# Selecting a head's experts in nine pieces between the dot products, and head 0's first experts from a corner of 64 sums

## The edit

The selection for the next head is cut into nine pieces, one behind each of the dots 0 to 8 (2 to 10 in head 1), instead of four parts. Within it the two halves of the scores are handled side by side, so that one `settle` serves both, and the masks for the two index halves go to two tiles at once (`hits`, the second in `cand_rest`). For head 0 the first eight experts are taken from the 8 x 8 corner of the sums, whose eight best are also the eight best of all 256. The second round over the scores and the full 16 x 16 grid, with the corner's eight best replaced by a large negative number, follow behind the signal for the first eight (`whole_grid`).

```diff
--- before.py
+++ after.py
@@ -1474,55 +1474,90 @@
             band_out(1)
             dve.sem_inc(row_free, RING)
 
-            def top16(values, rest, top, ix):
-
-
+            def settled():
                 me.settle()
                 dve.sem_inc(dve_held, 1)
-                me.put(V.max(top[:, 0:8], values))
-                me.settle()
-                dve.sem_inc(dve_held, 1)
-                me.put(V.max_index(ix[:, 0:8], top[:, 0:8], values))
-                me.put(V.match_replace(rest, top[:, 0:8], values, -3.0e38))
-                me.settle()
-                dve.sem_inc(dve_held, 1)
-                me.put(V.max(top[:, 8:16], rest))
-                me.settle()
-                dve.sem_inc(dve_held, 1)
-                me.put(V.max_index(ix[:, 8:16], top[:, 8:16], rest))
-
-            def select(n, par, scores=(), part=range(4), loaded=False):
-
-                if 0 in part:
+
+            def selection(n, par, scores=()):
+
+                halves = [slice(a * P, (a + 1) * P) for a in range(2)]
+                hits = [hit[:], cand_rest[:].rearrange("p (i j) -> p i j", i=TOPK)]
+
+                def tops(eight, values):
+                    settled()
+                    for a in range(2):
+                        me.put(V.max(tk_top[:, a, 8 * eight:8 * eight + 8], values[:, halves[a]]))
+
+                def first_tops():
                     for bank, count in scores:
                         dve.wait_ge(mm_out[bank], count)
-                    if not loaded:
-                        me.put(V.tensor_copy(tk_work[:], peer_sc[:, ds(n, 1), :].rearrange("p a k -> p (a k)")))
-                for a in range(2):
-                    if a in part:
-                        top16(tk_work[:, a * P:(a + 1) * P], tk_rest[:, a * P:(a + 1) * P], tk_top[:, a, :], tk_ix[:, a, :])
-                if 2 in part:
-                    me.settle()
-                    me.put(V.tensor_copy(tk_ixf[:], tk_ix[:]))
+                    me.put(V.tensor_copy(tk_work[:], peer_sc[:, ds(n, 1), :].rearrange("p a k -> p (a k)")))
+                    tops(0, tk_work)
+
+                def first_numbers():
+                    settled()
+                    for a in range(2):
+                        me.put(V.max_index(tk_ix[:, a, 0:8], tk_top[:, a, 0:8], tk_work[:, halves[a]]))
+                        me.put(V.match_replace(tk_rest[:, halves[a]], tk_top[:, a, 0:8], tk_work[:, halves[a]], -3.0e38))
+
+                def second_numbers():
+                    settled()
+                    for a in range(2):
+                        me.put(V.max_index(tk_ix[:, a, 8:16], tk_top[:, a, 8:16], tk_rest[:, halves[a]]))
                     me.put(V.tensor_tensor(cand[:].rearrange("p (i j) -> p i j", i=TOPK), tk_top[:, 0, :].unsqueeze(2).to_broadcast([P, TOPK, TOPK]),
                                            tk_top[:, 1, :].unsqueeze(1).to_broadcast([P, TOPK, TOPK]), ALU.add))
-                    top16(cand[:], cand_rest[:], best[par][:], pos[:])
+
+                def first_best():
+                    settled()
+                    me.put(V.tensor_copy(tk_ixf[:], tk_ix[:]))
+                    me.put(V.max(best[par][:, 0:8], cand[:]))
+
+                def first_places():
+                    settled()
+                    me.put(V.max_index(pos[:, 0:8], best[par][:, 0:8], cand[:]))
+                    me.put(V.match_replace(cand_rest[:], best[par][:, 0:8], cand[:], -3.0e38))
+
+                def second_best():
+                    settled()
+                    me.put(V.max(best[par][:, 8:16], cand_rest[:]))
+                    V.tensor_scalar(neg_best[par][:], best[par][:, 0:1], -1.0, None, ALU.mult).then_inc(best_ready, 1)
+
+                def second_places():
+                    settled()
+                    me.put(V.max_index(pos[:, 8:16], best[par][:, 8:16], cand_rest[:]))
+                    settled()
+                    me.put(V.tensor_scalar(pos_ij[:, 0, :], pos[:], 4, None, ALU.logical_shift_right))
+                    me.put(V.tensor_scalar(pos_ij[:, 1, :], pos[:], TOPK - 1, None, ALU.bitwise_and))
+
+                def experts():
+                    settled()
+                    me.link(V.tensor_copy(pos_f[:], pos_ij[:]))
+                    for a in range(2):
+                        me.put(V.tensor_tensor(hits[a], iota16[:].unsqueeze(1).to_broadcast([P, TOPK, TOPK]),
+                                               pos_f[:, a, :].unsqueeze(2).to_broadcast([P, TOPK, TOPK]), ALU.is_equal))
                     me.settle()
-                    V.tensor_scalar(neg_best[par][:], best[par][:, 0:1], -1.0, None, ALU.mult).then_inc(best_ready, 1)
-                if 3 in part:
-                    experts_of(par, 0, TOPK)
-
-            def experts_of(par, lo, hi):
-
-                r, w = slice(lo, hi), hi - lo
-                me.put(V.tensor_scalar(pos_ij[:, 0, r], pos[:, r], 4, None, ALU.logical_shift_right))
-                me.link(V.tensor_scalar(pos_ij[:, 1, r], pos[:, r], TOPK - 1, None, ALU.bitwise_and))
+                    for a in range(2):
+                        me.put(V.tensor_tensor(hits[a], hits[a], tk_ixf[:, a, :].unsqueeze(1).to_broadcast([P, TOPK, TOPK]), ALU.mult))
+                    me.settle()
+                    for a in range(2):
+                        me.put(V.tensor_reduce(picked[:, a, :], hits[a], axis=AX.X, op=ALU.add))
+                    me.settle()
+                    me.link(V.scalar_tensor_tensor(out=eidx_f[:], in0=picked[:, 0, :], scalar=float(NKEYS), in1=picked[:, 1, :], op0=ALU.mult, op1=ALU.add))
+                    V.tensor_copy(expert[par][:], eidx_f[:]).then_inc(expert_ready, 1)
+
+                return (first_tops, first_numbers, lambda: tops(1, tk_rest), second_numbers, first_best, first_places, second_best, second_places, experts)
+
+            def experts_of(par, lo, hi, side=TOPK):
+
+                r, w, c = slice(lo, hi), hi - lo, slice(0, side)
+                me.put(V.tensor_scalar(pos_ij[:, 0, r], pos[:, r], 4 if side == TOPK else 3, None, ALU.logical_shift_right))
+                me.link(V.tensor_scalar(pos_ij[:, 1, r], pos[:, r], side - 1, None, ALU.bitwise_and))
                 me.link(V.tensor_copy(pos_f[:, :, r], pos_ij[:, :, r]))
                 for a in range(2):
-                    me.link(V.tensor_tensor(hit[:, r, :], iota16[:].unsqueeze(1).to_broadcast([P, w, TOPK]),
-                                            pos_f[:, a, r].unsqueeze(2).to_broadcast([P, w, TOPK]), ALU.is_equal))
-                    me.link(V.tensor_tensor(hit[:, r, :], hit[:, r, :], tk_ixf[:, a, :].unsqueeze(1).to_broadcast([P, w, TOPK]), ALU.mult))
-                    me.link(V.tensor_reduce(picked[:, a, r], hit[:, r, :], axis=AX.X, op=ALU.add))
+                    me.link(V.tensor_tensor(hit[:, r, c], iota16[:, c].unsqueeze(1).to_broadcast([P, w, side]),
+                                            pos_f[:, a, r].unsqueeze(2).to_broadcast([P, w, side]), ALU.is_equal))
+                    me.link(V.tensor_tensor(hit[:, r, c], hit[:, r, c], tk_ixf[:, a, c].unsqueeze(1).to_broadcast([P, w, side]), ALU.mult))
+                    me.link(V.tensor_reduce(picked[:, a, r], hit[:, r, c], axis=AX.X, op=ALU.add))
                 me.link(V.scalar_tensor_tensor(out=eidx_f[:, r], in0=picked[:, 0, r], scalar=float(NKEYS), in1=picked[:, 1, r], op0=ALU.mult, op1=ALU.add))
                 V.tensor_copy(expert[par][:, r], eidx_f[:, r]).then_inc(expert_ready, 1)
 
@@ -1542,30 +1577,45 @@
                     if eight == 0:
                         me.put(V.match_replace(tk_rest[:, halves[a]], tk_top[:, a, cols], values[:, halves[a]], -3.0e38))
 
+            EIGHT = TOPK // 2
+            corner, corner_rest = cand_rest[:, 0:EIGHT * EIGHT], cand_rest[:, EIGHT * EIGHT:2 * EIGHT * EIGHT]
+
+            def sums(out, n):
+                return V.tensor_tensor(out.rearrange("p (i j) -> p i j", i=n), tk_top[:, 0, 0:n].unsqueeze(2).to_broadcast([P, n, n]),
+                                       tk_top[:, 1, 0:n].unsqueeze(1).to_broadcast([P, n, n]), ALU.add)
+
             def first_eight():
 
                 me.settle()
-                me.put(V.tensor_copy(tk_ixf[:], tk_ix[:]))
-                me.put(V.tensor_tensor(cand[:].rearrange("p (i j) -> p i j", i=TOPK), tk_top[:, 0, :].unsqueeze(2).to_broadcast([P, TOPK, TOPK]),
-                                       tk_top[:, 1, :].unsqueeze(1).to_broadcast([P, TOPK, TOPK]), ALU.add))
+                me.put(V.tensor_copy(tk_ixf[:, :, 0:EIGHT], tk_ix[:, :, 0:EIGHT]))
+                me.put(sums(corner, EIGHT))
                 me.settle()
                 dve.sem_inc(dve_held, 1)
-                me.put(V.max(best[0][:, 0:8], cand[:]))
+                me.put(V.max(best[0][:, 0:EIGHT], corner))
                 me.settle()
                 dve.sem_inc(dve_held, 1)
-                me.link(V.max_index(pos[:, 0:8], best[0][:, 0:8], cand[:]))
-                experts_of(0, 0, 8)
```

(28 more changed lines are left out.)

## The computation

```python
def block(xb):                                   # 128 tokens
    q = (xb @ w_query).reshape(128, 8, 2, 128)
    sc = jnp.einsum('thpd,hpkd->thpk', q, sub_keys)
    s_top, i_top = lax.top_k(sc, 16)
    cand = s_top[:, :, 0, :, None] + s_top[:, :, 1, None, :]
    cand_idx = i_top[:, :, 0, :, None] * 128 + i_top[:, :, 1, None, :]
    best, pos = lax.top_k(cand.reshape(128, 8, 256), 16)
    eidx = jnp.take_along_axis(cand_idx.reshape(128, 8, 256), pos, axis=-1)
    g = jax.nn.softmax(best, axis=-1)
    u = jnp.take(expert_u, eidx, axis=0)          # expert_u, expert_v: 16384 x 1024
    h = jax.nn.gelu(jnp.einsum('thkd,td->thk', u, xb))
    vv = jnp.take(expert_v, eidx, axis=0)
    return jnp.einsum('thk,thkd->td', g * h, vv)
```

## The kernel as it stood

| | before |
|---|---|
| time, median of 3 runs | 1175.79 us (1174.8 to 1176.77) |
| the profiled execution's own time | 1175.24 us |
| its span | 1173.5 us |
| TensorE (PE) busy | 1048.9 us, 89% |
| VectorE (DVE) busy | 809.2 us, 69% |
| ScalarE (ACT) busy | 612.5 us, 52% |
| GpSimd (POOL) busy | 314.4 us, 27% |
| gathers, dynamic queue of the software | 273.46 MB, 56.5% of the DMA engines' time |

### Profiler output for the unedited kernel

The page is one execution under the profiler, slowest core; times in us unless marked ns, Lnnn a source line. Parts: engine busy times, 40 slices in busy tenths (PEclk is TensorE's granted clock), DMA queues, the critical chain, the costliest instruction groups (busy, mean ns, idle before and its releaser), DMA issues.

```text
span 1173.5 us, 13281 instructions
## 1 busy us (share of the span) xinstructions
PE 1048.9 (89%) x3820; PEld 663.4 (57%) x3820; DVE 809.2 (69%) x1695; ACT 612.5 (52%) x1347; POOL 314.4 (27%) x283
## 2 busy tenths in 40 slices
PE   8999999999999999998999898878777777877787
PEld 7788888888888877884545454423222332322232
DVE  5763667665545588879697876776677678667755
ACT  7464564554545466836665555445434444454453
POOL 1000000100000000024455443445545444443451
PEclk9999999999999999999999999999999999999999
DMA  9463347965625754669999999999999999999997
GB/s 324 144 204 120 126 137 246 307 186 188 195 93 181 253 186 153 217 223 423 412 420 422 421 422 420 422 421 422 420 421 417 406 408 422 423 421 421 423 422 304
DMA packets 95761, 369.50 MB, mean 315 GB/s; under 512 B 6544, under 2 KB 30104, under 8 KB 63072
## 3 DMA queue, kind: packets, MB, share of 16 engines
q0 software_dynamic: 38464, 273.46, 56.5%
q1 hardware_dynamic: 57248, 95.45, 24.4%
HBM read 367.82 MB, written 1.06 MB: 314 GB/s over the span
## 4 chain that ended last, share of the span: by engine, by line
PE 51%; DMA 18%; DVE 16%; issue 7%; POOL 4%; ACT 3%; SPq 1%; POOLq 0%; DVEq 0%; ACTq 0%
DMA uv_ring<-in_peer_uv,expert 17%; PE gemm L1688 12%; PE gemm L1690 11%; PE gemm L1689 11%; PE gemm L2104 11%; DVE uv_ring L1575 5%; POOL uv_ring L479 4%; PE trb L1682 2%; DVE w_both L979 1%; PE mmb L1770 1%; DVE hit L1522 1%; DVE hit L1524 1%; DVE picked L1525 1%; DMA x_sb<-in_x 1%; ACT diag L937 1%
## 5 line engine op out<-in xcount | busy, mean ns | idle before, releaser
L2104 PE MATMUL gemm<-uv_ring,diag 128*128 128x512 f32 x1020 | 487.2, 620 | 111.7 <-ACT diag L937 111.5
L479 POOL DMA_INDIRECT uv_ring<-in_peer_uv,expert x256 | 303.1, 1184 | 400.2 <-PE gemm L2104 273.3
L1575 DVE CUSTOM_DVE_ANT_0 uv_ring<-uv_ring,gains_xT 128x1024 f32<-128x1024 f32 x256 | 309.4, 1223 | 139.3 <-DMA uv_ring<-in_peer_uv,expert 138.9
L2104 PEld LDWEIGHTS gemm<-uv_ring,diag 128*128 128x128 f32 x1020 | 188.6, 195 | 382.3 <-ACT diag L937 211.0
L979 DVE TENSOR_TENSOR w_both<-raw,w_both 128x1024 fp32r<-128x1024 f32 (+1 forms) x184 | 193.0, 1062 | 146.5 <-ACT w_both L532 146.2
L532 ACT ACTIVATE w_both<-raw 128x1024 fp32r<-128x1024 f32 (+1 forms) x184 | 168.8, 929 | 176.0 <-PE gemm L1690 174.1
L1689 PE MATMUL gemm<-w_both,hT_hi 128*128 128x512 f32 (+1 forms) x592 | 227.5, 384 | 0.0
L931 ACT ACTIVATE hid_g<-hid,scales 128x1 f32<-128x1 f32 x256 | 74.9, 293 | 280.1 <-DVE hid L1575 278.1
L1688 PE MATMUL gemm<-w_both,hT_hi 128*128 128x512 f32 (+1 forms) x544 | 215.6, 396 | 4.4 <-DVE w_both L979 4.2
L1690 PE MATMUL gemm<-w_both,hT_lo 128*128 128x512 f32 (+1 forms) x544 | 208.9, 384 | 0.0
L1689 PEld LDWEIGHTS gemm<-w_both,hT_hi 128*128 128x128 f32 x592 | 111.5, 188 | 26.3 <-issue 6.7
(11 more groups left out here) (277 smaller groups left out, 907.1 us busy)
## 6 DMA issues: line engine op xcount, KB each, us to landing
raw<-in_w_in SPq DMA_DIRECT2D x30, 1024.0 KB, 5.1
raw<-in_w_gate SPq DMA_DIRECT2D x22, 512.0 KB, 4.0
raw<-in_w_up SPq DMA_DIRECT2D x22, 512.0 KB, 4.9
raw<-in_w_down SPq DMA_DIRECT2D x22, 512.0 KB, 3.2
raw<-in_w_out SPq DMA_DIRECT2D x8, 1024.0 KB, 5.1
uv_ring<-in_peer_uv,expert POOLq DMA_INDIRECT x258, 13.4
raw<-in_w_ret_o SPq DMA_DIRECT2D x4, 1024.0 KB, 5.5
raw<-in_peer_w_query SPq DMA_DIRECT2D x4, 1024.0 KB, 5.1
```

Source lines behind the costliest of these rows:

```text
L479: nc.gpsimd.indirect_dma_start(out=uv_ring[k % RING][:, 0:width], out_offset=None, in_=peer_uv, in_offset=bass.IndirectOffsetOnAxis(ap=exp ...
L1575: V.tensor_tensor_reduce(out=u_row, in0=u_row, in1=xn[:, b, :], scale=1.0, scalar=0.0, op0=ALU.mult, op1=ALU.add, accum_out=hid[par][:, k: ...
L2104: last = nc.tensor.matmul(gemm[2 * b + n][:], diag[k % 4][:], uv_ring[k % RING][:, D + n * CHUNK:D + (n + 1) * CHUNK], start=(begin and k ...
```

## Timing with the edit

Change in run time: -0.21%.

| | before | after |
|---|---|---|
| time, median of 20 runs | 1175.28 us (1174.61 to 1176.77) | 1172.91 us (1171.88 to 1174.71) |
| ratio | | 0.9979, 95% interval 0.9973 to 0.9985 |
| span of the profiled execution | 1173.5 us | 1171.0 us |
| VectorE busy | 809.2 us | 794.3 us |
| GpSimd busy | 314.4 us | 359.6 us |

What follows compares the result with a forecast made beforehand. The prediction took the gathers to bound the kernel from about 530 us on. From 1175.8 us it took 1.2 us for the start and 1.8 us for the dips, giving 1172.8 us, range 1169.5 to 1176.5 us.

Steps and rivals of the forecast that it cites:

- the gathers bound the stage: From about 530 us to the end, DMA reads expert rows at 406 to 424 GB/s, whatever the engines do.
- The start: Head 0's first two gathers come some 2.3 us sooner; TensorE holds the third and seventh, so 1.2 us is counted.
- The two savings behind the 2.3 us: Head 0: second-eight search moved behind the signal, 1.3 us; smaller sums, maximum, index and mask steps, an estimated 1 us.
- The dips: Slices at 372, 412, 406 and 408 GB/s lose 2.8 us; nine short selection pieces should return about 1.8 us.
- the later dips: Around 920 us: 372 GB/s for 10 us, about 1.2 us lost, after GpSimd waited 4.91 us for a free row.
- The way to slower: Next head's experts come one dot later; 15 heads starting gathers 0.4 us late give 1180.6 us; slower has chance 0.10.

## Review

### Why the time fell by 2.4 us, and what of the prediction held

**The main cause.** In the first of the 16 heads of the experts' stage the DMA engines do not set the pace. VectorE does, and behind it TensorE; and the change makes VectorE faster exactly there. From the first to the tenth dot product of that head it took 25.7 us before, 2.85 us a row, and 22.9 us after, 2.54 us a row, while a row takes the DMA engines about 2.5 us. Before, TensorE ran out of rows to multiply and stood idle for 2.49 us until 548.91 us; from 550 to 590 us it was then busy without a pause and could not catch up, so it freed the ring's buffers late, and from 560 to 580 us the DMA engines moved 406 GB/s. After, its matmuls came 3.3 us sooner and the rate was 422 GB/s. The traces of all the kernels measured keep this order: the sooner TensorE begins the eight matmuls of rows 10 and 11 of that head (at 562.5 us in the latest, 558.4 us in the soonest), the higher the rate from 560 to 580 us (from 367 to 422 GB/s). Only with that is the sooner start of the gathers kept: with the new start and the old selection the kernel took 1175.82 us against 1175.29 us for the kernel before (ratio 1.0007, interval 0.9998 to 1.0016); with the nine pieces and the old start it took 1174.23 us (0.9993); with both, on the same chip, 1173.46 us (0.9982). The parts alone add up to a gain of 0.5 us, together they give 1.8. In the kernel before the granted clock was also down to 0.83 from 550 to 560 us; with the new start and the old selection it was 1.00 there and the loss was larger, so a slow clock is not needed for it.

**That the gathers bound the stage.** The prediction said that the DMA engines are the limit from 530 us on, at 420 to 423 GB/s, whatever the other engines do. That holds between about 600 and 860 us, where both kernels read at 421 GB/s. It does not hold for the first 35 us, where in the kernel before VectorE never waited for a row until 564.0 us, and on the profile's chain of waits no transfer stands between 530 and 599 us. The rate near the ceiling from 530 to 560 us came from the backlog of six gathers issued ahead and was not a sign that the DMA engines set the pace.

**The start, counted at 1.2 us.** The size was near in the bytes: the first gather came 2.2 us sooner (2.3 said), the third and seventh hardly moved (TensorE held both, as said), and 1.4 us worth of bytes more were read from 520 to 530 us. The two savings behind the 2.3 us were right too (1.3 us for the second search, 1.0 us for the smaller rest), although the 0.24 us given for a maximum over 128 elements is half of a pair that overlaps; one alone takes 0.29 us. But the step that took this as time won by itself failed. With the new start alone the 0.6 us of bytes gained by 540 us were outweighed by 1.7 us lost from 540 to 600 us, at 354 and 379 GB/s where the kernel before had 406. Moving a transfer forward pays only if the engine that frees its buffer is not already behind.

**The dips, counted at 1.8 us from nine short pieces.** The sum is near: 0.7 us between 540 and 600 us, 0.9 us between 600 and 1140 us, read from the bytes of one execution. The reason given was only half right. It named the spread. With the same new instructions in four lumps at the old places the time was 1173.55 us against 1173.46 us: no difference that eleven runs can show. With the old instructions spread over nine dots the time was 1174.61 us against 1175.88 us for the kernel before on that chip (0.9988), and VectorE needed 24.5 us to the tenth dot, in between; that kernel also lost something to late experts, see below. What both have in common, and the prediction did not count, is that VectorE gets through sooner: by working on the two halves side by side (one wait for two results) and by letting waits pass behind a dot. The six mask passes of a selection show the first, in the changed kernel:

```profile
909.80 0.43 DVE L1536 TENSOR_TENSOR hit<-iota,pos_f 128x256 f32<-128x256 f32 x1
910.14 0.42 DVE L1536 TENSOR_TENSOR cand_rest<-iota,pos_f 128x256 f32<-128x256 f32 x1
910.59 0.42 DVE L1540 TENSOR_TENSOR hit<-hit,tk_ixf 128x256 f32<-128x256 f32 x1
...
912.17 0.17 DVE L1545 SCALAR_TENSOR_TENSOR eidx_f<-picked 128x16 f32<-128x16 f32 x1
```

Two passes that don't depend on each other start 0.34 us apart, a dependent one 0.45 us later; from the first to the instruction behind the sixth it is 2.37 us. Before, each started 0.46 us after the last one, the first at 909.64 us, and the six took 2.74 us:

```profile
912.38 0.17 DVE L1526 SCALAR_TENSOR_TENSOR eidx_f<-picked 128x16 f32<-128x16 f32 x1
```

The Trainium skill, in "VectorE: DVE Perf Modes", section "The DRAIN you can't avoid", found no difference between eight copies with a semaphore after each and with one at the end, though it adds that a next operation that is not held starts earlier; the section "Rules for kernel authors" says to minimize operations, not semaphores. Here the measurement differs from that rule: the same six passes with half the waits took 0.37 us less.

**TensorE's clock behind a lump.** The prediction priced the later dips from a stretch at 372 GB/s, but said only that GpSimd waited for a free row. The trace of the kernel before shows one step more. TensorE in it, behind the lump of selection work on VectorE from 909 to 913 us:

```profile
915.18 7.11 PE L2104 MATMUL gemm<-uv_ring,diag 128*128 128x512 f32 x12 [2.18 <-ACT diag L937]
```

And the changed kernel at the same place:

```profile
914.91 5.43 PE L2155 MATMUL gemm<-uv_ring,diag 128*128 128x512 f32 x12 [2.03 <-ACT diag L937]
```

Twelve matmuls took 7.11 us before, where the granted clock from 915 to 920 us was 0.66 (part of it at 1.2 GHz, the rest at 2.4), and 5.43 us after at 1.00. From 900 to 910 us TensorE had been busy for 6.58 us before and 7.98 us after, and it was idle for 2.18 and 2.03 us right ahead of the twelve. The Trainium skill, "TensorE: Matmul & The Clock Gate", section on the HAM clock gate, says that the clock goes by how busy TensorE has been; the trace agrees on the direction at this place. It does not at every place: in the kernel before TensorE was busy for 6.60 us from 1020 to 1030 us, and the clock stayed at 1.00. The changed kernel has drops too (0.92 from 970 to 980 us with 397 GB/s), and they fall elsewhere in each execution, so how much the clock gives or takes in the later heads was not measured.

**What the later heads give.** This stays open. With the nine pieces only in the first two heads the ratio was 0.9988, and the median was 1.8 us under that of the kernel before, as with the whole change on the other chip: by the medians the later heads give nothing. By the bytes they give something. Between 600 and 1140 us the four traces with the new instructions in all heads (two of the changed kernel, one with the old start, one with the four lumps) stand 0.7 to 1.4 us ahead of the kernel before; the three with the old instructions in the later heads stand between 0.3 us behind and 0.1 us ahead. Each is one execution.

**The way to slower.** The prediction feared that the experts, out one dot later, would leave the DMA queue empty at 15 head borders (1180.6 us). The queue did not run empty, but the margin is nearly gone. Before, a head's first gather started 4.9 us or more behind its experts at 14 of the 15 borders. In the changed kernel it starts 0.9 to 1.2 us behind them at 12 of the 15, and 0.9 us is what it takes when the gather has waited for them. The profiled execution of the changed kernel shows no such wait at a border; a second execution of it shows one, at the second border:

```profile
597.20 1.06 POOL L479 DMA_INDIRECT uv_ring<-in_peer_uv,expert  x1 [4.09 <-DVE expert L1546]
```

It did no harm there, as rows issued ahead kept the rate at 422 GB/s from 590 to 600 us. With the old instructions spread over nine dots, whose experts are out later still, GpSimd waited at 12 borders, and from 590 to 610 us the rate fell to 404 and 397 GB/s.

**The size and the range.** 1172.8 us was said and 1172.91 measured, inside the range of 1169.5 to 1176.5 us. That they are so close is in part luck. The gain said was 3.0 us, counted from the median of three runs, 1175.8 us; over 20 runs the kernel before took 1175.28 us, and the gain was 2.4 us. And the two terms were taken as independent, and they are not: the start alone gave nothing.

### What to carry to other kernels

A transfer rate near its ceiling does not say who sets the pace while a backlog is being worked off: look for the first wait of the consuming engine for its data. Ahead of that point a sooner transfer can be handed back in full, as it was here, and the consumer's own chain is what pays; two changes, one on either side of a queue, have to be tried together. Where an engine's chain is bound by waits for its own results, interleave two independent chains, or put other work between the links, before cutting anything out. When the last piece of such a chain releases another engine, look at how far behind it that engine starts: here the slack behind the experts shrank from 4.0 us to at most 0.3 us at most borders (the distances above less the 0.9 us that a gather needs). That costs nothing yet, and the next change can make it cost.

### What the runs showed of the hardware

GpSimd's busy time rose by 45 us (314.4 to 359.6) in a kernel that got faster. In steady stretches of the changed kernel a gather's instruction lasts 1.75 us with 0.73 us ahead of it:

```profile
903.74 1.75 POOL L479 DMA_INDIRECT uv_ring<-in_peer_uv,expert  x1 [0.73 <-issue]
906.22 1.77 POOL L479 DMA_INDIRECT uv_ring<-in_peer_uv,expert  x1 [0.73 <-issue]
```

That is 2.48 us from one to the next, the pace of a row at 421 GB/s (1.05 MB each, 2.49 us); where rows come free in a bunch it lasts 0.94 us. So the span of such an instruction seems to hold a wait for room in the queue. That is read from the spans, no run tried it.
